# An attention layer pair on one core: the values of a window one point earlier, the transposed p evicted after the exponential, and the bias table written from another queue

## The chip, the core and the metric

The kernel runs on one core of a Trainium2 chip. The metric is the device time of one execution in microseconds (us). TensorE (PE) multiplies, VectorE (DVE) and ScalarE (ACT) do the elementwise work, GpSimd (POOL) does little and issues DMAs, and SyncE (SP) issues most DMAs. Each engine works through its own list of instructions in order, and waits on semaphores for the others. All DMAs run on 16 DMA engines.

## The reference

Two layers follow each other on 512 tokens of width 2048. The change touches only the first: windowed attention with 32 query heads, 4 key and value heads, a window of 128 and a learned bias by distance. Cut to that:

```python
q, k, v, gate = split(rms_norm(x) @ w_in)
q, k = rms_norm(q) * q_gain, rms_norm(k) * k_gain
bias = rel_table[t5_bucket(dist)]                  # (32 heads, 128, 256)
for each block j of 128 queries, with keys of blocks j-1 and j:
    s = q_j . k * scale + bias;  masked outside 0 <= dist < 128
    m = max(max(s), sink)
    p = exp(s - m);  p = p / (sum(p) + exp(sink - m))
    o_j = p . v
x = x + (o * silu(gate)) @ w_out
```

The second layer (stick-breaking and differential attention) is untouched.

## The kernel before

**Products.** Every projection is made in tiles of 128 output columns by 512 tokens. For precision each weight and each x is split into a high and a low part, so a tile is 16 chunks of three matmuls (`L465`: wh by xh, wh by xl, wl by xh). The weights of a tile (1 MB) come into one of two slots of `raw` by two DMAs of SP, a half each; ACT rounds each quarter to `wh` (L901), DVE forms `wl` (L1338), always one tile ahead of PE. `w_lo` counts the quarters; SP reloads a slot once its quarters are split.

**Points.** After every second chunk of a tile, PE calls a function with the number of the point, 0 to 7. So the small work of attention is threaded through the products in an order that is written out by hand. ACT and DVE run over the same numbers of points, and put the splits of the next tile's weights at the even ones.

**First, four key and value tiles** (kv tiles 0 to 3, 64 columns of k and 64 of v each). The square sum of each k is made one tile late, in the points of the next tile: DVE evicts (`kv_evict`), ACT squares (`kv_chain`), PE sums over the head (`kv_stat_of`, L520), ACT takes the root (`kv_rstd`), DVE scales (`kv_finish`), ACT and DVE split the result (`kv_split`), and PE transposes v (`kv_transpose`, L528). `first_factors` (L512, L516) runs once, in tile 1: PE spreads the row factors of the first norm, which DVE writes as diagonals, and makes the table of biases, `rel_mm`, which DVE writes to `relb` (32 heads by 383 distances), `rel_ok`.

**The bias table in memory.** One DMA writes each head's row of 383 values 128 times, each time shifted by one place, to the scratch tensor `rel_rows` (32 x 128 x 383 values, 6,128 KB). After it, POOL reads for each unit a block of 256 KB, in which row p is the bias of query p. `relb` lies where the probabilities `p1` lie later.

**Then 16 units**, numbered u = 4i + g: two query heads of key head g. A unit has two tiles: queries and gate. Its attention has 16 points: 0 to 7 in its own gate tile, 8 to 15 in the query tile of the next unit. The last unit's points 8 to 15 have no tile around them. For the four blocks j of queries:

- PE makes the scores S (`swa_scores`, L562 and L563, SWA_S: points 3, 5, 7, 9).
- ACT evicts them with the query factor (`swa_evict`, L998), two instructions, at the same points; DVE adds the bias and takes the maximum (`swa_bias`, L1429) one point later.
- ACT takes the exponential (`swa_exp`, L1008 and, for the sink, L1010) two points after the scores; DVE scales by the sum (`swa_scale`, L1439 to L1443) three after.
- PE transposes p (`swa_transpose`, L573, SWA_T: points 7, 9, 11, 13); ACT copies the result to `pT` (`swa_pT`, L1017) at the same points.
- PE multiplies pT by v (`swa_values`, L586, SWA_PV: points 9, 11, 13, 15), and waits for `a_pT` to do so.

DVE gates the result (`swa_out`). ACT also has the gate's functions (L1023, L1025, L1029) at points 9 and 11.

The kv tiles are called tiles 0 to 3 of all tiles below, the first query tile is tile 4.

Of the kernel before, what the change touches and what calls it, by code (L numbers as in the profile page):

```python
# [17 lines left out]
P = 128  # L18
# [16 lines left out]
REL_PITCH = 4 * P  # L35
# [58 lines left out]
def build(nc, x, rel_bias, norm1, w_in1, q_gain1, k_gain1, sinks, w_out1, meta, norm2, w_in2, q_gain2, k_gain2,  # L94
          lq1, lk1, lq2, lk2, subln, w_out2, c_mats, c_rope, c_causal, c_strict, c_rel, rel_rows, x1, out):
    with ExitStack() as ctx:
# [183 lines left out]

        SWA_S = {3: 0, 5: 1, 7: 2, 9: 3}
        SWA_T = {7: 0, 9: 1, 11: 2, 13: 3}
        SWA_PV = {9: 0, 11: 1, 13: 2, 15: 3}

        def sb_tile(n):

# [9 lines left out]
        def _(sp):  # L296
# [22 lines left out]
            for g in range(1, KV):  # L319
                kv_weights(g)  # L320


            def unit_loads(i, g):
                u = 4 * i + g
# [75 lines left out]
        @block.gpsimd  # L400
        def _(pool):
            for col, g in enumerate((q_gain1, k_gain1, q_gain2, k_gain2)):
                for half in range(2):
                    pool.dma_start(gains[HD * half:HD * half + HD, col:col + 1],
                                   g.rearrange("(p a) -> p a", a=1)).then_inc(c_in, 16)
            pool.dma_start(gains[:, 4:5], subln.rearrange("(p a) -> p a", a=1)).then_inc(c_in, 16)
            pool.dma_start(sink[:, 1, :], sinks.rearrange("(a n) -> a n", a=1).broadcast_to([P, HEADS])).then_inc(c_in, 16)
            pool.dma_start(relw[:, :], rel_bias).then_inc(c_in, 16)
            pool.dma_start(relc[:, :, :], c_rel.rearrange("k p m -> p k m")).then_inc(c_in, 16)

            def bias_rows(i, g):

                after(pool, a_neg, 8 * (4 * i + g - 1))
                pool.dma_start(bias[:, g % 2, :, :],
                               rel_rows[ds((8 * g + 2 * i) * P, 2 * P), P - 1:3 * P - 1]
                               .rearrange("(h p) c -> p h c", p=P)).then_inc(bias_in[g % 2], 16)

            pool.wait_ge(rel_ok, 1)
            pool.dma_start(bass.AP(tensor=rel_rows.tensor, offset=0,
                                   ap=[[P * REL_PITCH, HEADS], [REL_PITCH + 1, P], [1, REL_COLS]]),  # L420
                           relb[:, :].rearrange("h (a n) -> h a n", a=1).broadcast_to([HEADS, P, REL_COLS])).then_inc(rel_out, 16)
            pool.wait_ge(rel_out, 16)
            bias_rows(0, 0)
            pool.wait_ge(sink_ok, 1)

            def sinks_of(i, g):
                u = 4 * i + g

                after(pool, a_es, 8 * (u - 1))
                pool.tensor_copy(sink_u[:, g % 2, :, :], sink[:, :, ds(8 * g + 2 * i, 2)]).then_inc(sinku_ok, 1)  # L430

            for g in range(KV):
                if g:
                    bias_rows(0, g)
                sinks_of(0, g)
            for i in range(1, UNITS):
                for g in range(KV):
                    bias_rows(i, g)
                    sinks_of(i, g)

            pool.wait_ge(a_out, 8 * UNITS)
            pool.dma_start(metar[:, :], meta).then_inc(m_in, 16)
            pool.dma_start(strict, c_strict.rearrange("k p m -> p k m")).then_inc(m_in, 16)
            for n, v in enumerate((lq1, lk1, lq2, lk2)):
                pool.dma_start(lamv[:, n, :], v.rearrange("(a n) -> a n", a=1).broadcast_to([P, HD])).then_inc(m_in, 16)
            pool.dma_start(rope[:, :, :], c_rope.rearrange("k p m -> p k m")).then_inc(c2_in, 16)
            pool.dma_start(causal[:, :], c_causal).then_inc(c2_in, 16)

            def sb_query_weights(h):

                after(pool, w_lo, 4 * (T_HEAD + 8 * h + SBQ - 2) + 4)
                pool.dma_start(raw[:, 0, :, :], w2_v[:, :, ds(P * h, P)]).then_inc(sbq_in, 16)

            sb_query_weights(0)
            with pool.Fori(1, N2) as h:
                sb_query_weights(h)
# [3 lines left out]
        def _(pe):  # L460
# [69 lines left out]

            for g in range(KV):
                def at_point(p, g=g):
                    if g == 1 and p == 3:
                        first_factors()
                    if g and p == 5:
                        kv_stat_of(g - 1)
                    if g and p == 6:
                        kv_transpose(g - 1)
                if g == 1:
                    pe.wait_ge(x_lo, KC)  # L540
                gemm(T_KV + g, g % 2, [G[:, g, :]], PLAIN, at_point, next_chunk if g == 0 else None)
# [59 lines left out]
            def swa_window(i, g, attend):  # L601
                u, gp = 4 * i + g, window(i, g)[1]

                def query_step(p):
                    if attend:
                        swa_step(u - 1, gp, 8 + p)
                    elif p in (5, 6):
                        (kv_stat_of if p == 5 else kv_transpose)(KV - 1)

                if isinstance(u, int) and u < 2:  # L610
                    pe.wait_ge(kv_ln, u + 1)
                after(pe, q_lo, 2 * u)
                after(pe, q_sq, u)
                gemm(T_UNIT + 2 * u, 0, [G[:, 0, :]], PLAIN, query_step)
                if isinstance(u, int) and u == 0:
                    pe.wait_ge(kv_ln, 2)
                after(pe, g_ev, u)
                gemm(T_UNIT + 2 * u + 1, 1, [G[:, 1, :]], PLAIN, lambda p: swa_step(u, g, p))
# [248 lines left out]
        def _(act):  # L867
# [87 lines left out]

            for g in range(1, KV):
                for m in range(POINTS):
                    if m == 4:
                        kv_chain(g - 1)
                    if m == 6:  # L960
                        kv_rstd(g - 1)
                    if m % 2 == 0:
                        split((g + 1) // 2, (g + 1) % 2, m // 2, kv_loaded(g + 1))
                    if m == 7:
                        kv_split(g - 1)


            def q_split(u):
# [19 lines left out]
            def swa_evict(u, j):  # L988
                width = P if j == 0 else 2 * P
                after(act, a_s, 4 * u + j + 1)  # L990
                after(act, q_rs, u + 1)
                if isinstance(u, int) and u == 0:
                    act.wait_ge(rel_out, 16)

                after(act, a_t, 4 * u + j - 1)
                for hh in range(2):
                    n = 2 * j + hh
                    mm = A(p1[:, 2 * (j % 2) + hh, 0:width], S[:, j % 2, 2 * P * hh:2 * P * hh + width], ACT.Copy,  # L998
                           scale=rq[:, 1, n:n + 1])
                mm.then_inc(a_ev, 1)  # L1000
# [30 lines left out]
            def swa_step(u, g, m):  # L1031
                if m == 0:
                    q_split(u)
                if m == 2:
                    q_rstd(u)
                if m in SWA_T:
                    swa_pT(u, SWA_T[m])
                if m in SWA_S:
                    swa_evict(u, SWA_S[m])
                if m - 2 in SWA_S:  # L1040
                    swa_exp(u, g, SWA_S[m - 2])
                if m == 9:
                    gate_exp(u)
                if m == 11:
                    gate_sigmoid(u)

            def swa_window(i, g, attend):
                u = 4 * i + g
                for m in range(8):
                    if attend:  # L1050
                        swa_step(u - 1, window(i, g)[1], 8 + m)
                    elif m == 4:
                        kv_chain(KV - 1)
                    elif m == 6:
                        kv_rstd(KV - 1)
                    elif m == 7:
                        kv_split(KV - 1)
                    if m % 2 == 0:
                        split(T_UNIT // 2 + u, 1, m // 2, unit_loaded(u, 1))
                for m in range(8):  # L1060
                    swa_step(u, g, m)
                    if m % 2 == 0:
                        split(T_UNIT // 2 + u + 1, 0, m // 2, unit_loaded(u + 1, 0))
# [267 lines left out]
        def _(dve):  # L1331
# [77 lines left out]

            for g in range(1, KV):  # L1410
                for m in range(POINTS):
                    if m == 3:
                        kv_evict(g - 1)
                    if m == 7:
                        kv_finish(g - 1)
                        kv_split(g - 1)
                    if m % 2 == 0:
                        split((g + 1) // 2, (g + 1) % 2, m // 2)
# [75 lines left out]
            def swa_window(i, g, attend):  # L1494
                u = 4 * i + g
                ip, gp = window(i, g)
                for m in range(8):
                    if attend:
                        swa_step(ip, u - 1, gp, 8 + m)
                    elif m == 3:  # L1500
                        kv_evict(KV - 1)
                    elif m == 7:
                        kv_finish(KV - 1)
                        kv_split(KV - 1)
                    if m % 2 == 0:
                        split(T_UNIT // 2 + u, 1, m // 2)
# [331 lines left out]
```

## Time and profile before

| what | value |
|---|---|
| median of three runs (range) | 1956.23 us (1953.62 to 1958.39) |
| the profiled execution | 1953.62 us, span 1951.9 us |
| PE busy | 1901.4 us, 97% of the span |
| DVE, ACT, POOL busy | 47%, 44%, 2% |
| matmuls of L465 by themselves | 3 x 2624 |
| PE clock granted, mean | 0.988 of full |
| DMA, mean | 89 GB/s; 191 and 210 in the first two fortieths of the span |
| one unit to the next, as PE's query statistics (L548) repeat | 30.4 us |

PE is busy nearly always, and its records are 0.39 us long while matmuls of 512 columns start 0.23 us apart: they overlap, and a record's end is modelled. A gap between starts is thus more telling than the idle time beside it. An idle time in brackets is put down to what ended last among the things that the instruction waited for.

### The profile page before, as it was taken

The numbers are of one execution on the slowest core, as the hardware profiler recorded it, in microseconds if no ns is written. First come the engines' busy times: TensorE is split into PE (matmuls) and PEld (weight loads), VectorE is DVE, ScalarE is ACT, GpSimd is POOL, SyncE is SP. The second block draws the span as 40 slices with busy tenths as digits, with TensorE's granted clock in tenths as the row PEclk, the third lists the DMA queues.
The fourth block names the chain that finished last, engine by engine and source line by source line (L and its number), as shares of the span: only waits on it lengthen the run. The fifth ranks groups of instructions, "written<-read, shape, count | busy, mean of one in ns | idle before, by whom it ended". The sixth has DMA issues, their size and how long they took to land.

```text
span 1951.9 us, 28287 instructions
## 1 busy us (share of the span) xinstructions
PE 1901.4 (97%) x9973; PEld 1548.6 (79%) x9973; DVE 916.6 (47%) x2224; ACT 849.3 (44%) x1946; POOL 37.0 (2%) x65
## 2 busy tenths in 40 slices
PE   7899999999979999999999999999999999979999
PEld 5688788888868888888788887878878788757887
DVE  5455656556554335345444454444544445434231
ACT  4355656556564324335244352433534335343221
POOL 1000000000000000000000000000000000000000
PEclk9999999999999999999999999999999999989999
DMA  7922223222206454322222222222222222204543
GB/s 191 210 76 76 78 79 87 71 76 84 74 22 171 137 145 126 86 73 72 65 76 72 70 67 65 74 78 64 75 67 65 78 66 77 64 0 136 144 130 85
DMA packets 297107, 173.47 MB, mean 89 GB/s; under 512 B 22880, under 2 KB 285616, under 8 KB 297024
## 3 DMA queue, kind: packets, MB, share of 16 engines
q1 hardware_dynamic: 290256, 151.28, 27.5%
q0 software_dynamic: 5696, 20.25, 4.3%
q10 hardware_dynamic: 1088, 1.08, 0.3%
q8 instruction: 38, 0.62, 0.1%
q14 instruction: 29, 0.24, 0.0%
HBM read 156.86 MB, written 14.66 MB: 88 GB/s over the span
## 4 chain that ended last, share of the span: by engine, by line
PE 92%; DVE 3%; DMA 2%; ACT 2%; issue 1%; SPq 0%; ACTq 0%; DVEq 0%
PE G L465 73%; PE S L751 2%; DMA raw<-in_swa_w_in 2%; PE G L586 1%; PE O L824 1%; PE S L796 1%; PE O L768 1%; PE O L586 1%; PE G L573 1%; PE T L742 1%; PE T L573 1%; PE S L563 1%; PE S L813 1%; PE S L562 1%; PE S L810 1%
## 5 line engine op out<-in xcount | busy, mean ns | idle before, releaser
L465 PE MATMUL G<-xh,wh 128*128 128x512 f32 (+1 forms) x2624 | 890.9, 371 | 7.8 <-DVE xl L1523 4.9
L465 PE MATMUL G<-xl,wh 128*128 128x512 f32 (+1 forms) x2624 | 845.2, 354 | 0.0
L465 PE MATMUL G<-xh,wl 128*128 128x512 f32 (+1 forms) x2624 | 841.7, 353 | 0.0
L465 PEld LDWEIGHTS G<-xh,wh 128*128 128x128 f32 x2624 | 466.0, 190 | 107.4 <-issue 35.9
L465 PEld LDWEIGHTS G<-xh,wl 128*128 128x128 f32 x2624 | 462.1, 189 | 69.9
L465 PEld LDWEIGHTS G<-xl,wh 128*128 128x128 f32 x2624 | 462.1, 189 | 63.9 <-issue 3.3
L1338 DVE TENSOR_TENSOR wl<-raw,wh 128x512 fp32r<-128x512 f32 x528 | 353.2, 687 | 315.6 <-ACT wh L901 314.2
L901 ACT ACTIVATE wh<-raw 128x512 fp32r<-128x512 f32 x528 | 313.8, 619 | 128.9 <-PE G L465 104.6
L1215 ACT ACTIVATE att<-att,st 128x144 f32<-128x144 f32 (+3 forms) x64 | 36.9, 577 | 184.6 <-DVE wmeta L1708 103.4
L998 ACT ACTIVATE p<-S,rq 128x256 f32<-128x256 f32 (+1 forms) x128 | 50.2, 444 | 47.8 <-PE S L563 46.3
L1008 ACT ACTIVATE p<-p,st 128x256 f32<-128x256 f32 (+1 forms) x128 | 61.0, 477 | 0.0
L1439 DVE TENSOR_TENSOR st<-st 128x1 f32<-128x1 f32 x128 | 20.3, 158 | 83.3 <-ACT st L1010 83.3
L1429 DVE CUSTOM_DVE_ANT_0 p<-p,bias,sink_u 128x256 f32<-128x256 f32 (+1 forms) x128 | 52.5, 448 | 12.7 <-ACT p L998 12.7
L751 PE MATMUL S<-dfk,dfq 64*128 64x128 f32 (+3 forms) x128 | 52.6, 493 | 0.0
L1443 DVE TENSOR_SCALAR p<-p,st 128x256 f32<-128x256 f32 (+1 forms) x128 | 43.1, 337 | 4.5
L1250 ACT ACTIVATE att<-S 128x128 f32<-128x128 f32 (+4 forms) x40 | 18.4, 460 | 59.9 <-PE S L796 59.8
L1617 DVE TENSOR_TENSOR chain_raw<-G,rs 128x264 f32<-128x264 f32 (+1 forms) x56 | 24.0, 464 | 43.2 <-PE G L465 42.3
L1728 DVE TENSOR_TENSOR later<-later,att 128x128 f32<-128x128 f32 (+3 forms) x32 | 15.7, 491 | 51.0 <-PE S L813 51.0
L1793 DVE TENSOR_TENSOR chain_rs<-G,chain_sq 128x512 f32<-128x512 f32 x8 | 5.5, 692 | 68.9 <-PE G L465 68.9
L1010 ACT ACTIVATE st<-sink_u,st 128x1 f32<-128x1 f32 x128 | 36.7, 287 | 0.0
L1685 DVE COPY att<-smeta 128x16 f32<-128x16 f32 x64 | 11.1, 174 | 54.2 <-PE S L751 53.9
L562 PE MATMUL S<-kh,qs 128*128 128x256 f32 (+1 forms) x128 | 35.0, 296 | 0.0
(231 smaller groups left out, 1669.6 us busy)
## 6 DMA issues: line engine op xcount, KB each, us to landing
raw<-in_w_in SPq DMA_DIRECT2D x112, 512.0 KB, 4.0
raw<-in_swa_w_in SPq DMA_DIRECT2D x72, 512.0 KB, 3.9
raw<-in_swa_w_out SPq DMA_DIRECT2D x32, 512.0 KB, 5.1
raw<-in_w_out SPq DMA_DIRECT2D x32, 512.0 KB, 4.7
raw<-in_w_in POOLq DMA_DIRECT2D x8, 1024.0 KB, 7.9
rel_rows<-relb POOLq DMA_DIRECT2D x1, 6128.0 KB, 38.1
mixed<-in_x SPq DMA_DIRECT2D x4, 1024.0 KB, 8.9
bias<-rel_rows POOLq DMA_DIRECT2D x16, 256.0 KB, 3.3
```

The source lines that it names most:

```text
L465: mm = pe.matmul(d, w[:, slot, k, :], v[:, k, a:b], start=(k == 0 and n == 0), stop=(k == KC - 1 and n == 2))
L562: pe.matmul(dst, q_block, kh2[:, g, a:a + width], start=True, stop=False)
L573: mm = pe.transpose(dst[:, P * b:P * b + P], p1[:, 2 * (j % 2) + hh, P * s:P * s + P], ident)
L586: mm = pe.matmul(dst, v2[:, g, b, :, :].rearrange("p a n -> p (a n)"), pT1[:, j % 2, 2 * P * s:2 * P * s + 2 * P], start=(s == 0), stop=(s ...
L751: pe.matmul(S[:, n % 2, 0:P * (j + 1)], dfq[HD * c:HD * c + HD, P * j:P * j + P], dfk[HD * c:HD * c + HD, META:META + P * (j + 1)], start= ...
L901: A(wh[:, slot, q, :], raw[:, slot, q, :], ACT.Copy).then_inc(w_hi, 1)
L998: mm = A(p1[:, 2 * (j % 2) + hh, 0:width], S[:, j % 2, 2 * P * hh:2 * P * hh + width], ACT.Copy, scale=rq[:, 1, n:n + 1])
L1008: A(p, p, ACT.Exp, bias=st1[:, n, 0:1], scale=-1.0, accum_out=st1[:, n, 1:2]).then_inc(a_exp, 1)
L1215: A(prob[:, n % 2, 0:width], work[:, n % 2, 0:width], ACT.Exp, bias=st2[:, 1, n:n + 1], scale=-1.0, accum_out=st2[:, 2, n:n + 1]).then_inc ...
L1338: V.tensor_tensor(wl[:, slot, q, :], raw[:, slot, q, :], wh[:, slot, q, :].bitcast(F32), ALU.subtract).then_inc(w_lo, 1)
L1429: V.tensor_tensor_reduce(p, p, bias[:, g % 2, hh, 2 * P - width:2 * P], -HD ** -0.5, sink_u[:, g % 2, 0, hh:hh + 1], ALU.add, ALU.min, st1 ...
L1443: V.tensor_scalar(p, p, st1[:, n, 4:5], None, ALU.mult).then_inc(a_p, 1)
```

## The change

Five edits, all in the order of the first layer:

- `swa_values` stands one point earlier on PE.
- On ACT, `swa_pT` comes behind `swa_evict` and `swa_exp` of the same point.
- The steps of the kv chain stand 1 to 3 points earlier on PE, ACT and DVE; `first_factors` at point 1 instead of 3.
- The write of `rel_rows` is issued by SP, behind the weights of kv tile 3 and ahead of those of the first unit, instead of by POOL. The wait for `rel_ok` goes with it.
- ACT no longer waits for `rel_out` before the first unit's eviction.

```diff
-        SWA_PV = {9: 0, 11: 1, 13: 2, 15: 3}
+        SWA_PV = {8: 0, 10: 1, 12: 2, 14: 3}
...
             for g in range(1, KV):
                 kv_weights(g)
+            sp.wait_ge(rel_ok, 1)
+            sp.dma_start(bass.AP(tensor=rel_rows.tensor, offset=0,
+                                 ap=[[P * REL_PITCH, HEADS], [REL_PITCH + 1, P], [1, REL_COLS]]),
+                         relb[:, :].rearrange("h (a n) -> h a n", a=1).broadcast_to([HEADS, P, REL_COLS])).then_inc(rel_out, 16)
...
-            pool.wait_ge(rel_ok, 1)
-            pool.dma_start(bass.AP(tensor=rel_rows.tensor, offset=0,
...
             pool.wait_ge(rel_out, 16)
             bias_rows(0, 0)
...
-                    if g == 1 and p == 3:
+                    if g == 1 and p == 1:
                         first_factors()
-                    if g and p == 5:
+                    if g and p == 3:
                         kv_stat_of(g - 1)
-                    if g and p == 6:
+                    if g and p == 4:
                         kv_transpose(g - 1)
...
             for g in range(1, KV):
                 for m in range(POINTS):
+                    if m == 1:
+                        kv_chain(g - 1)
                     if m == 4:
-                        kv_chain(g - 1)
+                        kv_rstd(g - 1)
                     if m == 6:
-                        kv_rstd(g - 1)
+                        kv_split(g - 1)
                     if m % 2 == 0:
                         split((g + 1) // 2, (g + 1) % 2, m // 2, kv_loaded(g + 1))
-                    if m == 7:
-                        kv_split(g - 1)
...
-                if isinstance(u, int) and u == 0:
-                    act.wait_ge(rel_out, 16)
...
                 if m == 2:
                     q_rstd(u)
-                if m in SWA_T:
-                    swa_pT(u, SWA_T[m])
                 if m in SWA_S:
                     swa_evict(u, SWA_S[m])
                 if m - 2 in SWA_S:
                     swa_exp(u, g, SWA_S[m - 2])
+                if m in SWA_T:
+                    swa_pT(u, SWA_T[m])
...
-                    if m == 3:
+                    if m == 0:
                         kv_evict(g - 1)
+                    if m == 5:
+                        kv_finish(g - 1)
                     if m == 7:
-                        kv_finish(g - 1)
                         kv_split(g - 1)
```

The last hunk is DVE's; kv tile 3's steps, in the first unit's query tile, move in the same way on all three engines.

ACT in a unit at point 7, before. T and G are the banks of the transposes, S that of the scores; in brackets stand the semaphores waited for.

```order
L1017 ACTIVATE pT<-T 128x256 [waits a_pv,a_t]
L998 ACTIVATE p<-S,rq 128x256 [waits a_t,q_rs,a_s]
L998 ACTIVATE p<-S,rq 128x256
L1008 ACTIVATE p,st<-p,st 128x256 [waits a_neg]
L1010 ACTIVATE st<-sink_u,st 128x1 [waits sinku_ok]
L1008 ACTIVATE p,st<-p,st 128x256 [waits a_neg]
L1010 ACTIVATE st<-sink_u,st 128x1 [waits sinku_ok]
```

The same point of ACT after the change (its lines are two lower):

```order
L996 ACTIVATE p<-S,rq 128x256 [waits a_t,q_rs,a_s]
L996 ACTIVATE p<-S,rq 128x256
L1006 ACTIVATE p,st<-p,st 128x256 [waits a_neg]
L1008 ACTIVATE st<-sink_u,st 128x1 [waits sinku_ok]
L1006 ACTIVATE p,st<-p,st 128x256 [waits a_neg]
L1008 ACTIVATE st<-sink_u,st 128x1 [waits sinku_ok]
L1015 ACTIVATE pT<-T 128x256 [waits a_pv,a_t]
```

The copy of the transposed p was ahead of the two evictions and the four instructions of the exponentials, and now stands behind all six.

PE in a unit, the difference from point 9 to point 10: O is the bank of the first two blocks' values.

```order
 L562 MATMUL S<-kh,qs 128x256
 L563 MATMUL S<-kl,qs 128x256
-L586 MATMUL O<-pT,v 128x256 [waits kv_v,a_pT]
...
+L465 MATMUL G<-xh,wh 128x512 [waits w_lo]
+L465 MATMUL G<-xl,wh 128x512
+L465 MATMUL G<-xh,wl 128x512
+L465 MATMUL G<-xh,wh 128x512
+L465 MATMUL G<-xl,wh 128x512
+L465 MATMUL G<-xh,wl 128x512
+L586 MATMUL O<-pT,v 128x256 [waits a_pT]
+L586 MATMUL O<-pT,v 128x256
```

The values of block 0 (one matmul) are gone from behind the scores of point 9, since they are at point 8 now, and those of block 1 (two matmuls) stand six products further on, at point 10 instead of point 11.

SP's queue at its start, the difference:

```order
 L312 DMA raw<-in_swa_w_in 128x16x64 [waits w_lo]
 L312 DMA raw<-in_swa_w_in 128x16x64
+L323 DMA rel_rows<-relb 32x128x383 [waits rel_ok]
 L302 DMA raw<-in_swa_w_in 128x8x128 [waits w_lo] x64
```

The write stands between the last kv weights and the 64 loads of the units; the first two of these are the halves of tile 4.

ACT in kv tile 3, before: its rows for the next tile's splits and for the chain of kv tile 2.

```order
L901 ACTIVATE wh<-raw 128x512 [waits tile_done,raw_in0]
L901 ACTIVATE wh<-raw 128x512
L943 ACTIVATE chain_sq<-chain_raw 128x512 [waits kv_t,kv_ev]
L901 ACTIVATE wh<-raw 128x512 [waits raw_late0]
L947 ACTIVATE chain_rs<-G,eps 128x512 [waits kv_stat]
```

And after:

```order
L901 ACTIVATE wh<-raw 128x512 [waits tile_done,raw_in0]
L943 ACTIVATE chain_sq<-chain_raw 128x512 [waits kv_t,kv_ev]
L901 ACTIVATE wh<-raw 128x512
L947 ACTIVATE chain_rs<-G,eps 128x512 [waits kv_stat]
L949 ACTIVATE chain_rs<-chain_rs 128x512 [waits kv_ln]
L901 ACTIVATE wh<-raw 128x512 [waits raw_late0]
```

In both, the square of kv tile 2 stands behind the first split of tile 4, which waits for the first half of its weights; it now stands ahead of the second split.

## Rows read from the trace of the kernel before

**Rows 1.** Waits of PE over the span: total, times, longest (us).

```profile
PE G L573 <- DVE p L1443: 9.2, 17, 3.1
```

**Rows 2.** ACT's timeline, 353 to 363 us: start, duration, instruction, [idle before].

```profile
353.85 0.38 ACT L1017 ACTIVATE pT<-T 128x256 f32<-128x256 f32 x1 [0.74 <-PE T L573]
354.33 0.84 ACT L998 ACTIVATE p<-S,rq 128x256 f32<-128x256 f32 x2
355.06 0.50 ACT L1008 ACTIVATE p<-p,st 128x256 f32<-128x256 f32 x1
...
356.42 0.62 ACT L901 ACTIVATE wh<-raw 128x512 fp32r<-128x512 f32 x1
358.05 0.60 ACT L1017 ACTIVATE pT<-G 128x512 f32<-128x512 f32 x1 [1.00 <-PE G L573]
358.54 0.83 ACT L998 ACTIVATE p<-S,rq 128x256 f32<-128x256 f32 x2
...
360.61 0.63 ACT L1023 ACTIVATE gate_e<-y_col 128x512 f32<-128x512 f32 x1
...
361.81 0.61 ACT L901 ACTIVATE wh<-raw 128x512 fp32r<-128x512 f32 x1
```

**Rows 3.** PE's timeline in the same unit, 354 to 358 us.

```profile
354.01 0.28 PE L563 MATMUL S<-kl,qs 128*128 128x256 f32 x1
354.13 0.39 PE L465 MATMUL G<-xh,wh 128*128 128x512 f32 x1
...
357.35 0.66 PE L573 MATMUL G<-mats,p 128*128 128x128 f32 x4 [0.29 <-DVE p L1443]
...
358.32 0.60 PE L586 MATMUL O<-pT,v 128*128 128x256 f32 x2
```

**Rows 4.** The chain that ended last, same unit: start, length, what.

```profile
358.48 0.43 PE O L586 x2
...
362.21 0.87 PE O L586 x4
363.07 2.78 PE G L465 x12
365.85 0.44 PE G L573 x4
```

**Rows 5.** DMA issues of the page: KB each, median us to landing.

```profile
rel_rows<-relb POOLq DMA_DIRECT2D x1, 6128.0 KB, 38.1
```

**Rows 6.** POOL's timeline, 25 to 125 us.

```profile
44.44 1.61 POOL L419 DMA_DIRECT2D rel_rows<-relb x1 [36.60 <-DVE relb L1383]
```

**Rows 7.** DMA queues, 56 to 60 us: packets, MB, share of 16 engines.

```profile
q0 software_dynamic: 163, 0.75, 95.7%
```

**Rows 8.** ACT's timeline, 25 to 125 us.

```profile
82.80 0.63 ACT L901 ACTIVATE wh<-raw 128x512 fp32r<-128x512 f32 x1 [14.62 <-DMA raw<-in_swa_w_in]
```

**Rows 9.** PE's timeline, 40 to 125 us.

```profile
71.58 1.02 PE L520 MATMUL G<-chain_sq,mats 128*128 128x512 f32 x2
...
84.23 0.50 PE L465 MATMUL G<-xh,wh 128*128 128x512 f32 x1 [2.85 <-DVE wl L1338]
...
91.30 1.40 PE L520 MATMUL G<-chain_sq,mats 128*128 128x512 f32 x2 [2.47 <-ACT chain_sq L943]
...
95.60 0.48 PE L465 MATMUL G<-xh,wh 128*128 128x512 f32 x1
```

**Rows 10.** Busy by engine (PE to POOL), 82 to 97 us; then PEclk, DMA, GB/s.

```profile
82.00:97.00 15.00, 10.30 (x30) 7.25 (x31) 8.88 (x14) 8.71 (x15) 2.22 (x4) 0.77 0.72 200
```

**Rows 11.** DMA queues, 82 to 84 us.

```profile
q1 hardware_dynamic: 1145, 0.58, 103.8%
```

**Rows 12.** PE's timeline, 36 to 46 us.

```profile
41.64 1.16 PE L512 MATMUL O<-sg,mats 128*128 128x128 f32 x8
```

**Rows 13.** DMA queues, 13 to 17 us, when x is loaded.

```profile
q1 hardware_dynamic: 857, 1.49, 104.3%
```

**Rows 14.** PE's timeline in the last unit, without products around it.

```profile
575.16 0.66 PE L573 MATMUL T<-mats,p 128*128 128x128 f32 x4 [2.20 <-DVE p L1443]
```

More of the change, by code:

```diff
@@ L416, in bias_rows @@
                                .rearrange("(h p) c -> p h c", p=P)).then_inc(bias_in[g % 2], 16)
-            pool.wait_ge(rel_ok, 1)
-            pool.dma_start(bass.AP(tensor=rel_rows.tensor, offset=0,
-                                   ap=[[P * REL_PITCH, HEADS], [REL_PITCH + 1, P], [1, REL_COLS]]),
-                           relb[:, :].rearrange("h (a n) -> h a n", a=1).broadcast_to([HEADS, P, REL_COLS])).then_inc(rel_out, 16)
             pool.wait_ge(rel_out, 16)
@@ L606, in query_step @@
                         swa_step(u - 1, gp, 8 + p)
-                    elif p in (5, 6):
-                        (kv_stat_of if p == 5 else kv_transpose)(KV - 1)
+                    elif p in (3, 4):
+                        (kv_stat_of if p == 3 else kv_transpose)(KV - 1)
                 if isinstance(u, int) and u < 2:
@@ L1051, in swa_window @@
                         swa_step(u - 1, window(i, g)[1], 8 + m)
+                    elif m == 1:
+                        kv_chain(KV - 1)
                     elif m == 4:
-                        kv_chain(KV - 1)
+                        kv_rstd(KV - 1)
                     elif m == 6:
-                        kv_rstd(KV - 1)
-                    elif m == 7:
                         kv_split(KV - 1)
@@ L1499, in swa_window @@
                         swa_step(ip, u - 1, gp, 8 + m)
-                    elif m == 3:
+                    elif m == 0:
                         kv_evict(KV - 1)
+                    elif m == 5:
+                        kv_finish(KV - 1)
                     elif m == 7:
-                        kv_finish(KV - 1)
                         kv_split(KV - 1)
```

## The prediction, made before the changed kernel ran

> **What bounds the kernel now.** I read the busy line first: PE is busy 97% of the span and no other compute engine half of it, so time is lost or won only where PE stops, or where its clock is granted at half. Then what PE waited for: its longest total is the transpose of L573 waiting for DVE's scaling of p, 9.2 us over 17 times, 3.1 of it once in the tail of the last unit, about 0.3 in each other unit [rows 1]. So little idle time is there to be taken away, and each wait that the change puts into PE's queue costs its full length. The reader should therefore look at what PE is made to wait for, not at how much work moves. Two places decide: the 15 attention units whose second half runs between the products of the next unit, and the first 100 us, where the table of position biases is written.
>
> I write T, S, V for PE's transposes, scores and values of a block j, and E, X, C for ACT's eviction of the scores, its exponential and its copy of the transposed p (pT). A point is six matmuls of a projection. Times are those of one unit of the trace.
>
> **The units.** V0 to V3 stand at points 9, 11, 13, 15 of PE's order before and at 8, 10, 12, 14 after; T and S stay. On ACT, C(j) came ahead of E(j+2) and X(j+1) of its point; now it comes behind both. The two edits meet: V(j) waits for C(j) and is one point earlier, and C(j) is later by an eviction and an exponential.
>
> Points 7 and 8. Before, C0 starts at 353.85, as soon as T0 is there, and E2 follows at 354.33; X1 ends at 356.42, where the weight split begins [rows 2]. E2 needs S2, whose last matmul starts at 354.01 and takes 0.28 [rows 3], so E2 can't begin earlier without C0 ahead of it: 354.33 stays, 356.42 stays, and C0 runs after it, 0.38, to 356.80. PE resumes its products at 354.13 [rows 3], and six of them, 1.39 (twelve take 2.78 [rows 4]), bring it to V0 at 355.52. It stands there until about 356.85: a wait of 1.33 us where there was none.
>
> Point 9. PE goes on with V0 (0.43) and six products (1.39) to T1 at 358.67. Before, PE had its products done at 354.13 and 2.78, 356.91, and T1 started at 357.35 with an idle stretch put down to DVE's p [rows 3, 4]. That loss of 0.44 is gone, since T1 now comes later than its data. E3 came 1.19 behind T1 (358.54 less 357.35 [rows 2, 3]), so it begins at 359.86. E3 and X2 take 360.61 less 358.54, 2.07 [rows 2], to 361.93; C1 takes 0.6, to about 362.5.
>
> Point 10. PE was through T1 and S3 0.97 after T1's start (358.32 [rows 3]); with six products more it is at V1 at 361.03 and waits to 362.5: 1.5 us.
>
> Point 12. C2 stands behind C1, the two gate functions (361.81 less 360.61, 1.2), a split (0.5) and X3 (1.36, as X1 from 355.06 to 356.42) [rows 2]: 362.4 and 3.1, and its own 0.5, is 366.0. PE does V1 (0.87), six products, T2 (0.44) and six products more [rows 4]: 362.5 and 4.1 is 366.6. No wait at V2, with 0.6 us to spare. C3 has only a split ahead of it and is done before PE reaches point 14.
>
> Sum for a unit: 1.33 and 1.5 added, 0.44 and some 0.05 of bubble removed, 2.3 us. Fifteen units (the last has no products behind it) give 35 us. In the last unit X3 may begin earlier and C0 now stands before V0; I count nothing. Bounds: if ACT's copies come half a us sooner than read here, 1.4 a unit, 21 us; if V2 waits too, whose cover of 0.6 us is thin, and each wait drags a bubble, 3.3 a unit, 50 us.
>
> **The table of position biases.** The write of it (6,128 KB, from 32 partitions) leaves POOL's queue for SP's, behind the weights of kv tile 3 and ahead of all unit weights. Before, it landed 38.1 us after its issue at 44.44, at 82.5 [rows 5, 6]; in four of those microseconds it moved 0.75 MB, 188 GB/s, in 96% of the DMA engines' time [rows 7]. So its bytes take 33 us and began to move near 48. Through all of it the second half of tile 4's weights crept: ACT had it at 82.80, after 14.6 us of waiting [rows 8]. PE, which had the first half, stood still 2.85 us before 84.23 and 2.47 before 91.30 [rows 9], and over 82 to 97 us its clock was granted at 0.77 [rows 10], some 6.9 us at the half (1.2 GHz) and so 3.4 us lost.
>
> After, both halves of tile 4 stand behind the write in one queue. If it moves as before, it ends at 80 to 81, since it starts a little sooner and shares with nothing of tile 4. The first half, 0.52 MB at the 0.29 MB per us at which SP's queue moved weights next [rows 11], is there at about 82. Now ACT's order bites: the first split of tile 4 stands ahead of kv_chain(2), whose square PE needs at point 3 of kv tile 3. Before, the kv_stat of point 5 was at 71.58 [rows 9]; point 3 is 2.8 earlier, 68.8. PE stands there until 82, a split and a square (0.63 each): 83.3. To the end of tile 4 there are 24 chunks of three matmuls, 0.695 each, 16.7, and two pairs of kv_stat and transposes, 1.6: 101.6, and with one slow stretch 103. Before, the last six matmuls of tile 4 began at 95.60 [rows 9], so it ended at 97.0: 6 us lost. first_factors at point 1 can't start before 41.6, since DVE's diag came only then and PE took it at once at point 3 (41.64 [rows 12]); these 2.8 us of waiting hide wholly in the later stall. ACT's wait for rel_out cost nothing before: it was over at 82.5, when the first attention unit was still to come. The earlier kv steps gain nothing while the weights behind them are late; without that stall they would still find PE never waiting for them (kv_stat and transposes of tiles 1 and 2 stopped PE for nothing that the waits show).
>
> Ends of this term: the x loads, rows of 2 KB in SP's own queue, moved 1.49 MB in 4 us [rows 13], 373 GB/s. At that rate the write takes 16.8 us and is over by 65; both old stalls and the slow clock go, 8.7 us, less the 2.8 of point 1 that nothing hides then: 6 won. At a rate a fifth lower than before, 13 lost. I take 6 lost, by the nearest row, the write itself.
>
> The Trainium skill ("SBUF — State Buffer", section "Door 1: The DMA port swizzle") has it that partitions 0 to 31 reach only 8 of the 16 ports between DMA and SBUF: 189 GB/s measured for 1 MiB, 218 at most. Rows 7 agree, with 188 GB/s from 32 partitions; by that rule the source limits the write and the queue doesn't matter, and the write takes 29 us at least.
>
> **Sum.** 35 and 6 are 41 us. The profiled execution took 1953.62, which gives 1994.6; it is the fastest of three whose median is 1956.23, which gives 1997.2. I say 1996.
>
> **Rivals.**
> (a) The write runs at twice the rate in SP's queue. For it speaks what that queue did in rows 13, against it what this write did in rows 7. Units 35 and start -6: 1984. 0.12. The Trainium skill ("DMA: Bandwidth & Descriptors", section "Issuing engine by pattern") calls the sync queue generally the faster one, which is this rival; the trace has no row of this write in it.
> (b) The clock answers the new waits. After idle stretches of 2.85 and 2.47 us PE's clock fell to half, after one of 2.20 it did not (T2 of the last unit at 575.16 took 0.66, as T1 at full clock [rows 14, 3]). The new waits are shorter, which speaks against, but come twice in 6 us. A slow stretch cost 1.7 us (3.4 for two); one in most units, partly spent in waiting: 20 us more, 2016. 0.12.
> (c) Faster. X(j+1) ahead of C(j) lets DVE scale p sooner, T's waits go, and C(j) is still there when V(j) is reached. Then the units win 0.6 each, 9 us, and with the start of (a) 15: 1941 to 1947. It is decided at V0, at 355.52: C0 would have to be over by then. E2 is held to 354.33 by S2, and 2.1 us stand between that and C0; I see no way round. 0.08.
> (d) The edits cancel: both waits under 0.3 us, paid by the freed 0.44, and a start that stays: 1956. 0.03.
>
> **How the numbers follow.** The forecast (both waits in every unit, the start between 0 and +13) has 0.65. 0.2%, 4 us, is about what a measurement of this kernel tells from no change. Low end: 21 for the units and -6 for the start, 1971; high end: 50 and 13, 2019, which holds (b) too. I take 1969 to 2020. Faster 0.09, same 0.03, slower 0.88.
>
> **What would show it.** In PE's waits a new line, V (L586) waiting for ACT's pT, about 1.3 and 1.5 us, some 30 times; the wait for DVE's p nearly gone; 32.7 us from unit to unit, by kv or query statistics, instead of 30.4. The write lands 35 to 38 us after its issue from SP; PE waits 10 to 15 us at a kv_stat near 70. The forecast is wrong if the units stay within 1 us of 30.4, if the write lands in under 25 us, or if the clock is granted at half between units.

## The result and the profile after

The changed kernel took 2002.48 us (median of four runs, 1998.05 to 2003.86), the kernel before 1955.05 on the same chip (four runs, 1953.62 to 1958.39): 1.0236 times as long, interval 1.0215 to 1.0257, 47 us slower. The profiled execution took 2000.68 us with a span of 1999.0, against 1953.62 and 1951.9 before.

The page of the profile of after, its busy line and its line of DMA issues for the table's write:

```profile
PE 1909.8 (96%) x9973; PEld 1552.3 (78%) x9973; DVE 917.6 (46%) x2224; ACT 849.0 (42%) x1946; POOL 35.3 (2%) x64
...
rel_rows<-relb SPq DMA_DIRECT2D x1, 6128.0 KB, 35.8
```

PE's share fell by one in a hundred. The write landed 35.8 us after its issue, against 38.1 [rows 5]: in SP's queue, with no weights beside it, it is hardly quicker.

PE's waits over the span of after (total, times, longest, in us):

```profile
PE O L586 <- ACT pT L1015: 42.7, 32, 2.8
PE G L520 <- ACT chain_sq L943: 8.0, 1, 8.0
...
PE O L512 <- DVE sg L1372: 2.9, 1, 2.9
...
PE G L586 <- ACT pT L1015: 1.7, 2, 1.0
```

The line of rows 1, the transposes waiting for DVE's p with 9.2 us, is gone. In its place stand 42.7 us in 32 waits: V0 and V1 of each of the 16 units, for ACT's copy. Below them are one stall of 8.0 at the kv statistics, where before there were one of 2.47 at the statistics and one of 2.85 for weights [rows 9], and a wait of 2.9 at point 1 of kv tile 1 that is new.

PE's timeline of after in one unit (start, duration, instruction, idle before), from T0 to V1:

```profile
381.71 0.44 PE L573 MATMUL T<-mats,p 128*128 128x128 f32 x2
...
382.34 0.28 PE L563 MATMUL S<-kl,qs 128*128 128x256 f32 x1
...
383.62 0.40 PE L465 MATMUL G<-xh,wl 128*128 128x512 f32 x1
385.16 0.70 PE L586 MATMUL O<-pT,v 128*128 128x256 f32 x2 [1.14 <-ACT pT L1015]
...
387.08 0.60 PE L573 MATMUL G<-mats,p 128*128 128x128 f32 x4
...
389.17 0.39 PE L465 MATMUL G<-xh,wl 128*128 128x512 f32 x1
390.91 1.13 PE L586 MATMUL O<-pT,v 128*128 128x256 f32 x4 [1.35 <-ACT pT L1015]
```

ACT's timeline of after in the same unit:

```profile
382.66 0.84 ACT L996 ACTIVATE p<-S,rq 128x256 f32<-128x256 f32 x2 [1.22 <-PE S L563]
383.38 0.51 ACT L1006 ACTIVATE p<-p,st 128x256 f32<-128x256 f32 x1
...
384.74 0.37 ACT L1015 ACTIVATE pT<-T 128x256 f32<-128x256 f32 x1
...
388.19 0.84 ACT L996 ACTIVATE p<-S,rq 128x256 f32<-128x256 f32 x2 [2.57 <-PE S L563]
...
390.27 0.58 ACT L1015 ACTIVATE pT<-G 128x512 f32<-128x512 f32 x1
```

Read the two together. C0 (L1015) ends at 385.11 and V0 starts at 385.16. Products follow each other every 0.23 us, so V0 would have started at 383.85: it is 1.31 us late. C1 ends at 390.85, V1 starts at 390.91 and would have started at 389.40: 1.51 late. The bracketed idle is smaller (1.14, 1.35), since the last product's modelled end overlaps. T0 is over at 382.15 (381.71 and 0.44), so its copy could have run at once and been over long before 383.85. But ACT first waits for S until 382.66 (the last half us of its 1.22 idle) and then works 2.08 us on the eviction and the exponentials; C0 begins at 384.74. It is the place of C in ACT's order that holds PE, not the amount of ACT's work: in the same stretch ACT is idle 1.22 and 2.57 us.

PE's timeline of after in the start:

```profile
41.49 2.08 PE L512 MATMUL O<-sg,mats 128*128 128x128 f32 x8 [2.90 <-DVE sg L1372]
43.49 1.48 PE L516 MATMUL T<-relc,relw 32*32 32x383 f32 x2
...
83.59 2.08 PE L520 MATMUL G<-chain_sq,mats 128*128 128x512 f32 x2 [8.03 <-ACT chain_sq L943]
```

The first factors begin at 41.49, as before [rows 12], but take 2.08 instead of 1.16. Windows of after (length, PE busy, PEclk, DMA share, GB/s) say why:

```profile
41.00:52.00 11.00, 10.51 (x27) 0.55 0.92 193
52.00:72.00 20.00, 20.00 (x91) 1.00 0.88 194
72.00:90.00 18.00, 9.97 (x34) 0.72 1.05 247
110.00:560.00 450.00, 415.06 (x2022) 1.00 0.25 72
```

The first of these windows in before:

```profile
41.00:52.00 11.00, 10.75 (x49) 1.00 0.96 232
```

Behind the 2.9 us wait, PE ran about ten us at the lower level of its clock (1.2 GHz); before, without that wait, the same window ran at full clock. The last row of after covers the units: PEclk is 1.00, so none of their 38 us is clock.

**Where the 47 us are.** The query statistics of a unit mark it. Before, the first were at 101.26 and one unit followed another every 30.40 us; after, 109.44 and 32.92 (570.26 to 603.18 for the last two). So the start costs 8.2, fifteen units cost 2.52 each, 37.8, and the last unit, from its statistics to the first product behind it, went from 26.4 to 28.05, 1.6. Together 47.6, against 47.1 between the two spans. The start varies from run to run: with the start of before, the first statistics stand at 101.13 to 103.11 in the traces of the kernel before and of four experiments below, and with the start of after at 109.44 and, in one experiment, 111.16. So the 8.2 is good to about two us; the ratios of the experiments are firmer.

### The profile page after: what moved, and what is told of

It is laid out like the page before. It is cut to its first block, busy times and chain, and to the rows that moved or that the text cites. A ratio compares the mean times of both kernels' runs of the same rounds, so it can differ in the third digit from the quotient of the medians.

```text
span 1999.0 us, 28285 instructions
## 1 busy us (share of the span) xinstructions
PE 1909.8 (96%) x9973; PEld 1552.3 (78%) x9973; DVE 917.6 (46%) x2224; ACT 849.0 (42%) x1946; POOL 35.3 (2%) x64
## 4 chain that ended last, share of the span: by engine, by line
PE 91%; ACT 4%; DMA 2%; DVE 1%; issue 1%; SPq 0%; ACTq 0%; DVEq 0%
PE G L465 72%; PE S L751 2%; DMA raw<-in_swa_w_in 2%; ACT p L1006 2%; PE G L586 2%; PE O L586 1%; PE O L824 1%; PE S L796 1%; PE O L768 1%; ACT p L996 1%; PE T L742 1%; PE S L563 1%; PE S L813 1%; PE G L573 1%; PE S L562 1%
## 5 line engine op out<-in xcount | busy, mean ns | idle before, releaser
L1213 ACT ACTIVATE att<-att,st 128x144 f32<-128x144 f32 (+3 forms) x64 | 36.9, 577 | 184.7 <-DVE wmeta L1708 103.4
L586 PE MATMUL O<-pT,v 128*128 128x256 f32 x96 | 29.3, 414 | 42.7 <-ACT pT L1015 42.7
L586 PEld LDWEIGHTS O<-pT,v 128*128 128x128 f32 x96 | 15.6, 188 | 57.0 <-ACT pT L1015 56.2
L586 PE MATMUL G<-pT,v 128*128 128x256 f32 x128 | 34.9, 397 | 1.7 <-ACT pT L1015 1.7
## 6 DMA issues: line engine op xcount, KB each, us to landing
rel_rows<-relb SPq DMA_DIRECT2D x1, 6128.0 KB, 35.8
```

Of the source, the lines that this page charges most:

```text
L586: mm = pe.matmul(dst, v2[:, g, b, :, :].rearrange("p a n -> p (a n)"), pT1[:, j % 2, 2 * P * s:2 * P * s + 2 * P], start=(s == 0), stop=(s ...
L1213: A(prob[:, n % 2, 0:width], work[:, n % 2, 0:width], ACT.Exp, bias=st2[:, 1, n:n + 1], scale=-1.0, accum_out=st2[:, 2, n:n + 1]).then_inc ...
```

## The experiments

All edits are made to the kernel before, but for the one that is made to the kernel with the earlier kv steps. The kernel before ran between them, at 1955 to 1956 us.

**The two unit edits, one at a time.** The first moves only the values:

```
-        SWA_PV = {9: 0, 11: 1, 13: 2, 15: 3}
+        SWA_PV = {8: 0, 10: 1, 12: 2, 14: 3}
```

> The kernel before with one edit: the values stand at points 8, 10, 12, 14 (ACT's order and the start as before). Theory (the two edits meet): C(j), ACT's copy of the transposed p, still comes at once after the transpose, 354.23 in the unit read, and PE reaches V0 only at 355.52, so no V waits. V0 moves ahead of T1 and fills most of the 0.44 us for which T1 waited for DVE: a unit of 30.0 us for 30.4, in all 6 us less, 1949. Rival (the earlier V is what costs, whatever ACT's order): half of the measured gain of a unit, 1.25 us for each, a unit of 31.6 and 1974.

Measured: 1949.88 us, ratio 0.9963 (0.9949 to 0.9977), 29.94 us a unit. PE's timeline of it:

```profile
351.93 0.39 PE L465 MATMUL G<-xh,wl 128*128 128x512 f32 x1
352.16 0.59 PE L586 MATMUL O<-pT,v 128*128 128x256 f32 x2
...
356.34 1.03 PE L586 MATMUL O<-pT,v 128*128 128x256 f32 x4
```

V0 follows the product by 0.23 and V1 has no wait in front of it. The transposes, with a V now ahead of them, find p ready: their wait fell from 9.2 us to two waits in the last unit. This half of the change is a gain of 6 us.

The second moves only the copies:

```
-                if m in SWA_T:
-                    swa_pT(u, SWA_T[m])
                 if m in SWA_S:
                     swa_evict(u, SWA_S[m])
                 if m - 2 in SWA_S:
                     swa_exp(u, g, SWA_S[m - 2])
+                if m in SWA_T:
+                    swa_pT(u, SWA_T[m])
```

> The kernel before with one edit: ACT's copy of the transposed p comes behind eviction and exponential of its point; the values stay at 9, 11, 13, 15. Theory (the two edits meet): C1 is done at about 361.1 and V1 of point 11 comes at 362.0, C0 at 356.8 against 358.3, C2 at 364.8 against 366.1: no V waits, the time stays, 1955, 3 up or down. Rival (the late copy is what costs): waits of 1.3 and 1.5 us remain, 1990.

Measured: 1953.59 us, ratio 0.9987 (0.9977 to 0.9996), 30.40 us a unit. PE's waits, 100 to 640 us:

```profile
PE G L573 <- DVE p L1443: 8.6, 17, 3.1
```

Before, the same line had 9.2 us [rows 1]; it is nearly unchanged, and no V waits. With V at its old point C has time to spare. The interval lies just below 1, some 2 us of gain; the unit is unchanged and the first statistics are at 101.13, so where these 2 us lie stays open.

Then both, with everything else as before:

> The kernel before with both edits of the units, start as before. Theory: all of the units' loss, from the traces 15 times 2.52 us and 1.6 in the last unit, 39.4, is here: 1994 to 1995. Rival (part of the units' loss comes from the start, by a clock or a queue left in another state): under 1985.

Measured: 1995.22 us, ratio 1.0201 (1.0184 to 1.0218), 32.91 us a unit. PE's waits, 100 to 640 us:

```profile
PE O L586 <- ACT pT L1017: 42.7, 32, 2.8
```

The same 42.7 us in 32 waits as in the changed kernel. Neither edit costs anything alone; together they cost 39.4 us between the medians. Each ate the slack that the other needed.

The last of the group has V early, but C in the middle, between E and X:

```
                 if m in SWA_S:
                     swa_evict(u, SWA_S[m])
+                if m in SWA_T:
+                    swa_pT(u, SWA_T[m])
                 if m - 2 in SWA_S:
                     swa_exp(u, g, SWA_S[m - 2])
```

> Values at 8, 10, 12, 14 and ACT's copy between the eviction and the exponential of its point. Theory (it is the time of the work ahead of the copy that PE waits for): C0 ends at 355.5, just when PE comes to V0, so V0 waits 0 to 0.1 us; X1 and with it DVE's p come 0.4 us later, so T1 waits 0.4 again: about as before, 1955, from 1950 to 1960. Rival (any place behind the eviction costs the same, since the eviction waits for the scores): 1975 to 1995.

Measured: 1957.51 us, ratio 1.0007 (0.9997 to 1.0016), about 30.5 us a unit. PE's waits, 100 to 640 us:

```profile
PE O L586 <- ACT pT L1017: 2.6, 2, 1.4
```

Thirty of the 32 waits are gone, and the two that stay are in the last unit. So it is the exponential ahead of the copy that makes V wait; behind the eviction alone C is in time, but the 6 us of the first experiment are not there either.

**The start, as a whole and in its two parts.** All the edits of the start, the units as before:

> The changed kernel with the units as before: all edits of the start (kv steps earlier, first_factors at point 1, the write in SP's queue, no wait for rel_out). Theory (the start costs what the traces show, 101.26 to 109.44 at the first unit's statistics): 8 us more than before, 1963. Rival (the 8 us are made up later, or belong to the units): 1955 to 1958.

Measured: 1963.74 us, ratio 1.0039 (1.0025 to 1.0053). PE's waits, 30 to 110 us:

```profile
PE G L520 <- ACT chain_sq L943: 10.1, 1, 10.1
PE O L512 <- DVE sg L1372: 2.9, 1, 2.9
```

By the ratio 7.6 us slower (8.5 between the medians), the start's part of the result. With the 39.3 of the two unit edits by their ratio this is 46.9 us, and the whole change cost 46.1 by its own. Only the write moved, kv steps as before:

```
+            sp.wait_ge(rel_ok, 1)
+            sp.dma_start(... rel_rows ... relb ...).then_inc(rel_out, 16)   # SP, behind kv weights
-            pool.wait_ge(rel_ok, 1)
-            pool.dma_start(... rel_rows ... relb ...).then_inc(rel_out, 16)
```

> The kernel before with the write of the bias table issued by SP between the kv weights and the unit weights; kv steps and first_factors as before. Theory (PE's stall is set by the first half of tile 4, which lands behind the write at about 82, and by the point at which PE needs kv_chain(2)): that point is 5 of tile 3 and not 3, so PE has 2.8 us more done when it stands: some 4 to 5 us over before, 1960. Rival (the whole loss of the start is the moved write): 8 us over before, 1963.

Measured: 1962.97 us, ratio 1.0034 (1.0021 to 1.0046). By the ratio it lost 6.6 us and by the medians 7.7, the figure of the rival. Its kv statistics on PE and the releasing work on ACT:

```profile
86.81 2.08 PE L520 MATMUL G<-chain_sq,mats 128*128 128x512 f32 x2 [13.77 <-ACT chain_sq L943]
```

ACT's timeline of the same kernel:

```profile
83.53 1.15 ACT L901 ACTIVATE wh<-raw 128x512 fp32r<-128x512 f32 x2 [17.44 <-DMA raw<-in_swa_w_in]
86.12 0.63 ACT L943 ACTIVATE chain_sq<-chain_raw 128x512 f32<-128x512 f32 x1 [1.44 <-DVE chain_raw L1392]
```

Two splits and DVE's chain stand between the landing and the square here, 3.3 us to PE; with the earlier kv steps it is 1.2 (84.26 to 85.46). PE in turn reaches the statistics with more work behind it here. So the two edits shift the stall, and the sum hardly moves.

Only the kv steps and first_factors earlier, the write on POOL's queue as before. Three of its lines (the other steps move as in the change):

```
-                    if m == 4:
+                    if m == 1:
                         kv_chain(g - 1)
-                    if m == 3:
+                    if m == 0:
                         kv_evict(g - 1)
-                    if g == 1 and p == 3:
+                    if g == 1 and p == 1:
                         first_factors()
```

> The kernel before with the kv steps and first_factors earlier, the write in POOL's queue as before. Theory (the earlier steps cost only because the write now stands ahead of tile 4's first half): the first half lands before the write as before, PE stands once, at kv_stat of kv tile 3 at point 3 of tile 4, until about 87, instead of twice; 2 us less to 2 us more than before, 1953 to 1958. Rival (the earlier steps themselves, by the wait of 2.9 us at point 1 and the half clock behind it, carry the loss): 1959 to 1962.

Measured: 1964.52 us, ratio 1.0042 (1.0028 to 1.0056). My theory fell: an edit that I had at nothing costs 8.2 us by the ratio (9.2 by the medians), by itself, and more than the rival's range had it. SP's timeline of it, 40 to 90 us:

```profile
48.75 38.25 SPq L302 DMA_DIRECT2D raw<-in_swa_w_in  x5
```

And POOL's:

```profile
46.52 1.61 POOL L419 DMA_DIRECT2D rel_rows<-relb  x1 [38.68 <-DVE relb L1383]
```

ACT's first split of tile 4 in it:

```profile
84.20 0.63 ACT L901 ACTIVATE wh<-raw 128x512 fp32r<-128x512 f32 x1 [15.51 <-DMA raw<-in_swa_w_in]
```

SP's timeline of before, 44 to 47 us:

```profile
45.36 0.37 SPq L302 DMA_DIRECT2D raw<-in_swa_w_in  x1
```

There the first half of tile 4 was issued at 45.36, within a microsecond of the write at 44.44 [rows 6], and got through; PE had it. Here it is issued at 48.75, 2.2 us behind the write, and ACT has it at 84.20 only. Its issue waits for a slot that a split of tile 2 frees, and that split now stands behind the kv chain of tile 0. To test this, the first two steps of kv tile 0's chain alone were put back, to point 3 of kv tile 1:

```
-                    if m == 1:
+                    if m == (3 if g == 1 else 1):
                         kv_chain(g - 1)
-                    if m == 0:
+                    if m == (3 if g == 1 else 0):
                         kv_evict(g - 1)
```

> As kv_only (kv steps earlier, the write in POOL's queue), but in kv tile 1 alone kv_evict and kv_chain stand at point 3, behind the first two splits of the next tile. Theory, formed from kv_only's trace (its first half of tile 4 was issued at 48.75, behind the start of the write, and not at 45.4 ahead of it, since its splits stood behind the chain of kv tile 0): the half is issued 1.3 to 2 us sooner, about when the write begins to move, and lands before 60; PE's stall at point 3 of tile 3 goes, the time is 1953 to 1958. Rival (the 8 us of kv_only come from the wait at point 1 and the half clock behind it): 1961 to 1965 again.

Measured: 1957.98 us, ratio 1.0014 (1.0004 to 1.0023). The first half was issued 0.9 us behind the write (46.65 in POOL's timeline) and came in time. SP's timeline of it, 40 to 90 us:

```profile
47.58 37.98 SPq L302 DMA_DIRECT2D raw<-in_swa_w_in  x5
```

PE's waits, 30 to 110 us:

```profile
PE G L520 <- ACT chain_sq L943: 5.3, 1, 5.3
PE O L512 <- DVE sg L1374: 2.9, 1, 2.9
```

By the ratios 5.5 of the 8.2 us (0.0042 less 0.0014) came back with two steps of one tile. What stays is the point 1 wait and a later stall, behind the second half, which ACT has at 85.41 here and had at 82.80 before [rows 8]. The point 1 wait has a part in that, for the write is issued later. DVE began its diagonals at 40.71 before and at 41.22 in the kernel with all kv steps earlier, and the table of biases (`relb`) at 43.59 and 45.67. From the one to the other it took 2.88 us before and 4.45 with the earlier steps (4.39 here), since PE made the first factors at the lower clock. The write, and with it the weights that land with its end, is 1.6 us later for it. No run moves first_factors alone.

**What limits the write.** If the 32 source partitions do, a source of 128 must be faster:

```
-    [[P * REL_PITCH, HEADS], [REL_PITCH + 1, P], [1, REL_COLS]],  relb[...]  -> [HEADS, P, REL_COLS]
+    [[HEADS * REL_PITCH, P], [REL_PITCH + 1, HEADS], [1, REL_COLS]],  mixed[...] -> [P, HEADS, REL_COLS]
```

> As the kernel before with the write in SP's queue ahead of tile 4, but the write's source is 128 partitions of another tile, 32 rows each, instead of 32 partitions, 128 rows each: the same number of rows and bytes, so the bias table holds other values. Theory (the source's 32 partitions limit the write): it lands in 17 to 22 us instead of 35.8, tile 4's weights are there before they are needed, and the time is 5 to 8 us under before, 1948. Rival (the short shifted rows at the target limit it): 33 to 36 us as before, and the time of the same kernel with the true source, about 1960.

It landed after 31.9 us, against 36.9 in the kernel with the write on SP's queue (one run, 1958.57 us). Its DMA queue, 50 to 54 us (packets, MB, share of 16 engines):

```profile
q1 hardware_dynamic: 684, 1.05, 108.0%
```

The same window with 32 partitions:

```profile
q1 hardware_dynamic: 506, 0.78, 90.0%
```

262 against 194 GB/s: more, but not the double. The theory's 17 to 22 us failed. The next candidate was the target, whose rows are shifted by one element each and so start at no round address; here they start at multiples of 2048 bytes:

```
-    ap=[[P * REL_PITCH, HEADS], [REL_PITCH + 1, P], [1, REL_COLS]]
+    ap=[[P * REL_PITCH, HEADS], [REL_PITCH, P], [1, REL_COLS]]
```

> As rel_sp, but the rows of the table are written each at a multiple of 2048 bytes, without the shift by one value: same source, number and length of rows, another target address, so the bias table holds other values. In rel_wide 128 source partitions brought the write only from 36.9 to 31.9 us. Theory (unaligned rows at the target cost the rest): under 30 us. Rival (the source and the 1,532 bytes of a row set the rate, the address does not): 36 to 37 us.

It landed after 38.5 us (1962.69 us, one run), and moved 0.77 MB in four us, as with the shift. So the shifted addresses are not what limits it. What limits the other part stays open.

**A version that beats both.** The write cut into four of 32 rows a head (`rel_piece`), on SP's queue: behind the kv weights, behind both halves of tile 4, and behind each half of tile 5; the values early, the copies in their old order. Its main lines:

```
+            rel_piece(0)
+            weights(T_UNIT, 0, w1_v, 0)
+            rel_piece(1)
+            weights(T_UNIT + 1, 1, w1_v, SWA_GATE, between=lambda: rel_piece(2))
+            rel_piece(3)
-            for g in range(KV):
+            for g in range(1, KV):
```

> A version meant to be faster than both: the kernel before, values at 8, 10, 12, 14 with ACT's order as before, and the write of the bias table cut into four DMAs of 32 rows a head in SP's queue: the first behind the kv weights, the others behind the whole of tile 4, the first half and the second half of tile 5. Theory (the loss of the start is the place of tile 4's weights behind 33 us of writing): each weight half waits for 9 us of writing at most, tile 4 is there by 60 and tile 5 by 80, the table by 90; both old stalls go, 8 us, and the units win 7 (30.4 to 29.94, 15 times): 1940. Rival (the DMA engines are full for 33 us whatever the order, so the stall only moves, to the bias of the first unit or to tile 6): 1947 to 1952.

Measured: 1937.90 us, ratio 0.9910 (0.9893 to 0.9926). Its window 30 to 110 us (length, PE busy, PEclk, DMA share, GB/s):

```profile
30.00:110.00 80.00, 79.75 (x368) 1.00 0.80 178
```

The same window of before:

```profile
30.00:110.00 80.00, 74.43 (x321) 0.96 0.75 171
```

PE isn't idle and its clock isn't lowered. The first statistics are at 91.70 instead of 101.26, 9.6 us won, and a unit takes 29.95. The last piece is issued at 67.99. POOL's timeline of it, its first read of the table:

```profile
86.87 0.74 POOL L427 DMA_DIRECT2D bias<-rel_rows  x1 [79.03 <-DMA rel_rows<-relb]
```

So all four have landed by 86.87, and DVE adds the bias first at 95.38, after a wait for ACT's scores and not for the table.

## Why it came out as it did, step by step

**V0 and V1 (right).** Predicted waits of 1.33 and 1.5 us, measured 1.31 and 1.51, in every unit, and the combination shown as the cause by the two edits apart (1949.88 and 1953.59) and together (1995.22).

**T1's wait gone, V2 without one (right).** No T (L573) waits in the units after, and V2 has no idle in front.

**The unit's sum (mechanism right, a term too small).** Predicted 2.3, measured 2.52. The waits add 2.82, so what is won back is 0.30 and not 0.49. The experiment with V alone shows how much there was to win back: 0.46, 30.40 to 29.94. Part of it goes in overlap lost at each wait: behind a V that waited the next product starts 0.1 us later than behind one that did not (0.35 for 0.24 behind V0, 0.78 for 0.68 behind V1). The upper bound of the prediction had such a bubble, its sum added none. Over fifteen units it is 3 of the 6 us by which the forecast was short.

**The last unit (counted at nothing; wrong, 1.6 us).** Its waits are longer, not shorter. PE's timeline of after there:

```profile
615.57 0.70 PE L586 MATMUL O<-pT,v 128*128 128x256 f32 x2 [2.54 <-ACT pT L1015]
...
619.97 1.16 PE L586 MATMUL O<-pT,v 128*128 128x256 f32 x4 [2.75 <-ACT pT L1015]
...
622.98 2.08 PE L586 MATMUL G<-pT,v 128*128 128x256 f32 x4 [1.00 <-ACT pT L1015]
```

Without products around them the values reach their turn sooner, and each waits for the copy behind an exponential; the last V shown took 2.08, twice its length in a unit, at the lower clock (PEclk 0.54 over 620 to 632).

**The write (right; the reason that the rule gives, only in part).** It landed 35.8 us after issue, 35 to 38 predicted, and rival (a) fell with it. I had taken from the Trainium skill ("SBUF — State Buffer", section "Door 1: The DMA port swizzle") that the source partitions limit it. 194 GB/s from 32 partitions agrees with the rule's 189; 262 GB/s from 128 shows, in one run, that the source is one limit and that another stands not far above it.

**The stall at the kv statistics (right in place and end, not in length; what follows it was priced too low).** PE resumed at 83.59, predicted 83.3. It stood 8.0 us and not 10 to 15, since ten slow microseconds brought it there late; a stall that ends with a landing hides the PE time lost ahead of it. From there to the first unit's statistics 25.85 us passed, and the prediction's figures imply 24.0 (tile 4's end at 103 and the 4.26 between that and the statistics before). Of the 1.9 us, 1.0 is clock: 83.6 to 89 ran at 0.55, 2.4 lost, where one slow stretch of 1.4 was counted. The rest is the two pairs of kv_stat and transposes: at full clock a pair holds up the products by 1.3 us (0.86 and 0.44), and the prediction had 1.6 for both. This makes 8.2 instead of 6.

**"The earlier kv steps gain nothing", "these 2.8 us hide wholly" (the step that failed).** That the start came out near the forecast is luck as far as these edits go: another cause was hidden under the first. The kv steps alone cost 8.2 us. I had followed what each moved step waits for, and not what stands behind it: splits of tile 2, which free the slot for tile 4's first half, whose issue fell behind the write (undone, 5.5 us came back). Nor did the 2.8 us hide wholly: PE's own loss did, but the table of biases, and the write behind it, came 1.6 us later. The write alone costs 6.6 and both together 7.6, all three inside each other's intervals, since each makes PE wait for tile 4's first half until the write is over. Their prices don't add, and undoing one of the two wins 1 us or less.

**The rivals.** (a) fell at 35.8 us, (b) at PEclk 1.00 in the units (after waits of 1.3 and 1.5 us the clock stayed; after one of 2.9 us it fell, and so it did behind the second of the two in the last unit, 2.54 and 2.75), (c) and (d) at the waits themselves. One thing of (c) is true: the units can win, 0.46 each, if V moves and C doesn't.

## What to carry to other kernels

When one instruction moves earlier in an in-order queue and what it waits for moves later in another, add the two shifts and set them against the slack in the timeline: here either edit was free and the pair cost 39 us. A move of small steps is to be followed to the DMA issues behind them: here a load that was issued 2.2 us behind a long transfer, and not 0.9, came with its end. A long transfer that nothing needs soon can be cut and laid between the loads that are needed; here that won 9.6 us at the start.

## What was not expected of the hardware

- The write of 1,532-byte rows ran at 188 GB/s in POOL's queue [rows 7] and 194 in SP's, while the same SP queue had moved x at 373 [rows 13]. From 128 partitions it made 262; with target rows at multiples of 2048 bytes it stayed at 36 to 39 us to landing.
- From 60 to 76 us the two queues moved as good as the same number of packets each, and so shared most unevenly by bytes. The DMA queues of before, 64 to 68 us (packets, MB, share of 16 engines), while the write and the second half of tile 4 both ran:

```profile
q0 software_dynamic: 171, 0.79, 97.4%
q1 hardware_dynamic: 171, 0.09, 7.2%
```

  One packet each, but the write's are 4.6 KB and the weights' 0.5 KB: 197 against 22 GB/s. Earlier the weights got less still: 70 packets to the write's 163 over 56 to 60 us, though their load had been issued at 50.44. A load issued 0.9 us behind the write was there for PE in time (before, and the kernel with two kv steps put back); one issued 2.2 us behind it came at 84.20 with the write's end.
- A single wait of 2.9 us near 41 us was followed by some ten us at 1.2 GHz (PEclk 0.55 in 41 to 52), dearer than the wait itself: 5 us. It showed in no wait, and the stall behind it took most of it in; what the traces show of its cost beyond that is the 1.6 us by which the write of the table came later.
